# Squares of the scan's output in groups of four chunks, token residues on VectorE alone, and a scale row by fp32r products, in a one-core hybrid layer

## The chip, the core and the metric

The kernel runs on one core of a Trainium2 chip. The metric is the device time of one execution in microseconds. Most executions agree within 0.3%. All arithmetic is fp32 or fp32r (a form of fp32 that TensorE takes in one pass; a value is carried as a rounded high part and a residue, the "low" part).

## What is computed

One layer (DEPTH = 1) over 256 latent tokens (x) and 256 context tokens, width D = 2048:

```python
hx = modulate(rms_norm(x, norm_g[0]), shift0, scale0)     # the same for ctx
zx, xx, bx, cx, dt = project(hx)                          # hx @ w_in, conv, silu
y = d_skip*xx + scan_forward + scan_backward              # Mamba-2 SSD, 64 heads x 64
yx = rms_norm(y * silu(zx), ssm_norm_g) @ w_out           # 4096 -> 2048
x = x + gate * yx
hx = modulate(rms_norm(x, norm_g[1]), shift1, scale1)
y = hier_moe(hx)                                          # top-1 of 4 groups, top-2 of its 8 experts
x = x + gate1 * y
```

The mean of squares inside the norm of `y * silu(z)` needs every one of the 4096 channels of a token; the kernel computes it beside the product with w_out and multiplies the product by its reciprocal root afterwards. The second norm is handled in the same way: routing logits and gathered rows are made from the plain residual stream and scaled later.

## The kernel before, in words

P = 128 partitions. The 4096 channels of y are IC = 32 chunks of 128 channels by L = 256 tokens, in GROUPS = 8 groups of GC = 4 chunks. Each engine has a program of its own, written out by hand, and they meet at counting semaphores (`s_...`).

**Scan.** For each of the eight groups TensorE projects, and VectorE, ScalarE and TensorE do the scan of the group before. The result, as high part and residue, goes to DRAM (`yh_d`, `yl_d`) and comes back by SyncE's queue as `yh` and `yl`, [P, 32, 256], one group a load (`s_yld[g]`).

**Output projection.** 32 tiles of 512 channels by 512 columns of w_out, listed in OTILES (numbered 0 to 31 in the texts), pass in order. SyncE loads a tile into `raw`. ScalarE (L767) makes the high part `whi` in four operations of 512 columns. VectorE (L977, in `out_lo`) makes the residue `wlo` in four operations that each read `raw` and `whi`. TensorE (L1730, in `out_tile`) runs three passes of eight products: `yh` by `whi`, `yl` by `whi`, `yh` by `wlo`. It waits for `s_hi` before the first and for `s_lo` before the third. `whi` and `wlo` have two slots each. `leave(nb)` (L1275) multiplies a finished quarter of the output by the gate; `residual(nb)` (L1283) scales and adds x.

**Squares.** Beside the tiles Pool sums the squares: for each of the 32 chunks it adds `yh` and `yl` (L648), squares the sum in place (L653; L651 for the first) and adds it to the running sum `ysq[:, 1]` (L655), each instruction waiting for the one before by a semaphore. Before tile 25 TensorE waits for `s_yss` to reach 32 and sums over partitions with a product by ones (L1798). Then VectorE (L1304), ScalarE (root, L849) and VectorE (reciprocal, L1309) make the scale of each token.

**Routing.** When the last tile is through (`M_END`), the residual stream `x1` is complete. TensorE turns it (L1782) and makes the logits (L1789). ScalarE makes the squares of x1 (L843), their root (L858), and the high parts `x1h` (L860), token block 1 first. Pool makes the residue `x1l` of block 1 (L666), VectorE that of block 0 (L1394). VectorE makes `rstdB`, the reciprocal root spread over 128 columns (L1327), picks experts (L1350 to L1390), TensorE ranks the tokens (L1823 to L1826), and VectorE writes one-hot rows (L1412, L1415), which say at which of 512 rows, sorted by expert, a token goes. Behind these VectorE computes the block tables (L1418 to L1451).

**Gather.** TensorE lays out the scale of each row, `rstdB` by the one-hot rows in fp32 (L1830), then for each of KC = 16 chunks of the model width, four products of `x1h` and `x1l` by the one-hot rows (L1837, L1838), into banks 4 to 7 in turn. VectorE copies the scale row to `rrow` (L1454) and scales each chunk out of its bank (L1458, `s_xgM`); chunk k of TensorE, from 4 on, waits until VectorE has scaled chunk k - 4. ScalarE adds the shift (L870).

**Experts.** Experts follow in blocks of 64 rows: gate and up products (L1875), down products (L1900), and the weighted rows back to their tokens (L1855). Weights come by SyncE's queue, 12.6 MB an expert, one expert ahead; a tile's load is issued when the tile's last use is through.

Of the kernel before, what the change touches and what calls it, by code (L numbers as in the profile page):

```python
# [22 lines left out]
F32 = mybir.dt.float32  # L23
F32R = mybir.dt.float32r
I32 = mybir.dt.int32
U32 = mybir.dt.uint32
ALU = mybir.AluOpType
# [3 lines left out]
P = 128  # L31
# [26 lines left out]
def build(nc, t):  # L58
# [70 lines left out]
    with ExitStack() as ctx:  # L129
# [84 lines left out]
        ysq = at("ysq", 152, [P, 2, L])  # L214
# [8 lines left out]
        rstdB = at("rstdB", 191, [P, TT, P])  # L223
# [360 lines left out]
        def _(pool):  # L584
# [57 lines left out]
            for k in range(IC):  # L642
                if k % GC == 0:
                    pool.wait_ge(s_yld[k // GC], 32)
                if k > 0:
                    pool.wait_ge(s_yss, k)
                yk = ysq[:, 1 if k == 0 else 0, :]
                pool.tensor_tensor(yk, yh[:, k, :].bitcast(F32), yl[:, k, :].bitcast(F32), ALU.add).then_inc(s_ysum, 1)  # L648
                pool.wait_ge(s_ysum, k + 1)
                if k == 0:  # L650
                    pool.tensor_tensor(yk, yk, yk, ALU.mult).then_inc(s_yss, 1)  # L651
                    continue
                pool.tensor_tensor(yk, yk, yk, ALU.mult).then_inc(s_ysq, 1)  # L653
                pool.wait_ge(s_ysq, k)
                pool.tensor_tensor(ysq[:, 1, :], ysq[:, 1, :], ysq[:, 0, :], ALU.add).then_inc(s_yss, 1)  # L655
# [9 lines left out]
            pool.wait_ge(s_x1h, 1)  # L665
            pool.tensor_tensor(x1l[:, 1, :], x1[:, 1, :], x1h[1][:, :].bitcast(F32), ALU.subtract).then_inc(s_x1l, 1)  # L666
# [4 lines left out]
        def _(act):  # L671
# [183 lines left out]
            square(0, 1536, 2, 6)  # L855
            square(1536, 2048, 6, 7)
            act.wait_ge(s_mean, 4)
            act.activation(rms[:, 6:8], ssq[:, 4:6], ACT.Sqrt).then_inc(s_rms, 1)  # L858
            for tt in range(TT):
                act.activation(x1h[1 - tt][:, :], x1[:, 1 - tt, :], ACT.Copy).then_inc(s_x1h, 1)  # L860
# [29 lines left out]
        def _(dve):  # L890
# [435 lines left out]
            for tt in range(TT):  # L1326
                dve.tensor_scalar(rstdB[:, tt, :], ones[:, :], rstd[:, 6 + tt:7 + tt], None, ALU.mult).then_inc(s_rstd, 1)  # L1327
# [16 lines left out]
            for tt in range(TT):  # L1344
                inc(dve.memset(rt[:, tt, 7, 0:8], NEG))
            dve.wait_ge(s_logit, TT)
# [46 lines left out]
            dve.wait_ge(s_x1h, 2)  # L1393
# [20 lines left out]
            for tt in range(TT):  # L1414
                dve.scalar_tensor_tensor(onehot[:, tt, :], iota_r[:, 0:ROWS], rt[:, tt, 6, 9:10], onehot[:, tt, :].bitcast(F32),  # L1415
                                         ALU.is_equal, ALU.add).then_inc(s_place, 1)

# [35 lines left out]
            dve.wait_ge(s_xg, 1)  # L1453
            dve.tensor_copy(rrow[:, :], banks[1][:, :]).then_inc(s_xgM, 1)  # L1454
            dve.wait_ge(s_xgM, 1)
            for k in range(KC):
                dve.wait_ge(s_xg, k + 2)
# [84 lines left out]
        def _(pe):  # L1542
# [250 lines left out]
            for i in range(NCH, NOT):  # L1793
                if i == OLAST[2] + 2:
                    pe.wait_ge(s_yss, IC)
# [141 lines left out]
```

## Time and profile before

| | us |
|---|---|
| median of 3 runs | 2125.74 (2125.37 to 2130.33) |
| the profiled execution | 2125.82 |
| its span | 2124.3 |
| TensorE busy in the span | 1958.4 (92%) |
| VectorE busy | 1229.8 (58%) |
| ScalarE busy | 496.5 (23%) |
| Pool busy | 153.7 (7%) |
| mean DMA rate | 308 GB/s |

Busy times are those of the profile; "idle before" names the time that an engine stood before an instruction and the one whose end let it go. In the chain of waits each piece is the work, or the wait, that held the end up at that time. PE is TensorE, DVE VectorE, ACT ScalarE, POOL GpSimd, SPq the queue of SyncE. A granted clock of 1.00 is 2.4 GHz, 0.50 is 1.2 GHz.

### The profile page before, as it was taken

What the parts mean: (1) busy time and instruction counts of PE and PEld (TensorE: products, weight loads), DVE (VectorE), ACT (ScalarE), POOL (GpSimd) and SP (SyncE); (2) the same over time, 40 slices, a digit from 0 to 9 for tenths busy, and PEclk for the clock granted to TensorE, in tenths of its full rate; (3) what the DMA queues carried; (4) which work ended last, traced back from release to release, by engine and by line L of the source; (5) the groups of instructions that cost most, each with busy time, mean ns of one, the idle gap of its engine ahead of it and who ended that gap; (6) DMA issues with size and microseconds to landing.
All of it is one profiled execution on the core that took longest, in us unless ns stands there. A gap on an engine that the chain in (4) does not pass through costs nothing.

```text
span 2124.3 us, 27901 instructions
## 1 busy us (share of the span) xinstructions
PE 1958.4 (92%) x10096; PEld 1213.4 (57%) x10097; DVE 1229.8 (58%) x2010; ACT 496.5 (23%) x577; POOL 153.7 (7%) x214
## 2 busy tenths in 40 slices
PE   5778999999999999999987999988999998899897
PEld 2357888888888888877876433333333333333332
DVE  2457898989999998988875433222332232333224
ACT  3233434343434243444443200000000000000000
POOL 0000010101000000002961000000000000000000
PEclk9789999999999999999998999999999999999999
DMA  9958577768686868596745699999999699999996
GB/s 360 317 162 266 173 237 213 240 182 267 183 256 179 255 188 249 174 334 244 257 165 218 275 426 428 425 426 425 427 429 425 255 426 426 425 428 426 425 427 274
DMA packets 293597, 654.10 MB, mean 308 GB/s; under 512 B 13408, under 2 KB 187904, under 8 KB 260912
## 3 DMA queue, kind: packets, MB, share of 16 engines
q1 hardware_dynamic: 284608, 626.86, 79.0%
q0 software_dynamic: 7984, 26.40, 3.8%
q8 instruction: 28, 0.46, 0.1%
q10 hardware_dynamic: 960, 0.23, 0.1%
q14 instruction: 17, 0.14, 0.0%
HBM read 642.81 MB, written 10.65 MB: 308 GB/s over the span
## 4 chain that ended last, share of the span: by engine, by line
DMA 27%; PE 19%; POOL 4%; DVE 1%; issue 1%; SPq 1%; ACT 0%; DVEq 0%; POOLq 0%
DMA wt<-in_moe_w_up 27%; PE bank L1875 13%; PE bank L1730 2%; POOL ysq L648 2%; POOL ysq L655 1%; PE bank L1900 1%; POOL ysq L653 1%; PE bank L1855 1%; SPq L536 1%; PE bank L1837 0%; PE bank L1838 0%; PE bank L1789 0%; PE bank L1782 0%; PE bank L1830 0%; DVE x L1502 0%
## 5 line engine op out<-in xcount | busy, mean ns | idle before, releaser
L1875 PE MATMUL bank<-wt,xe 128*64 128x512 f32 x1984 | 465.2, 624 | 75.8 <-DMA wt<-in_moe_w_up 75.8
L1502 DVE TENSOR_TENSOR x<-x,bank 128x512 f32<-128x512 f32 x256 | 158.5, 682 | 528.4 <-PE bank L1855 528.4
L1623 PE MATMUL bank<-hTh,whi 128*128 128x256 f32 (+1 forms) x1264 | 408.5, 343 | 9.5 <-ACT whi L716 6.6
L1624 PE MATMUL bank<-hTl,whi 128*128 128x256 f32 (+1 forms) x1264 | 401.9, 338 | 0.0
L1875 PEld LDWEIGHTS bank<-wt,xe 128*64 128x64 f32 x1984 | 162.7, 144 | 374.9 <-issue 374.9
L1623 PEld LDWEIGHTS bank<-hTh,whi 128*128 128x128 f32 x1264 | 242.9, 192 | 37.1 <-ACT whi L716 6.8
L1624 PEld LDWEIGHTS bank<-hTl,whi 128*128 128x128 f32 x1264 | 242.8, 192 | 24.1
L1630 PE MATMUL bank<-hTh,wlo 128*128 128x256 f32 (+1 forms) x1264 | 231.3, 336 | 0.9 <-DVE wlo L967 0.9
L1900 PE MATMUL bank<-wt,hdn 128*64 128x512 f32 x1024 | 226.8, 596 | 1.4 <-DVE hdn L1514 1.4
L879 ACT ACTIVATE gsb<-bank 128x512 f32<-128x512 f32 x32 | 19.1, 597 | 828.5 <-PE bank L1875 828.5
L1630 PEld LDWEIGHTS bank<-hTh,wlo 128*128 128x128 f32 x1264 | 196.9, 190 | 25.3 <-DVE wlo L967 1.1
L967 DVE TENSOR_TENSOR wlo<-raw,whi 128x2048 fp32r<-128x2048 f32 x80 | 182.9, 2287 | 30.0 <-ACT whi L716 29.7
L716 ACT ACTIVATE whi<-raw 128x2048 fp32r<-128x2048 f32 x80 | 153.3, 1916 | 166.9 <-DMA raw<-in_ssm_w_in 164.9
L1255 DVE SCALAR_TENSOR_TENSOR arow<-raw,cvec,arow 128x512 f32<-128x512 f32 x240 | 180.2, 751 | 16.9 <-DMA raw<-in_ada_w 9.8
L1900 PEld LDWEIGHTS bank<-wt,hdn 128*64 128x64 f32 x1024 | 70.7, 137 | 153.0 <-issue 127.9
L1855 PE MATMUL bank<-osb,gTb 64*128 64x512 f32 x512 | 138.2, 622 | 1.7 <-DVE osb L1531 1.7
L977 DVE SCALAR_TENSOR_TENSOR wlo<-raw,packs,whi 128x512 fp32r<-128x512 f32 x128 | 113.5, 949 | 33.3 <-ACT whi L767 33.3
L1531 DVE TENSOR_TENSOR osb<-bank,gate_h 128x512 f32<-128x512 f32 x64 | 41.2, 686 | 109.2 <-PE bank L1900 109.2
L767 ACT ACTIVATE whi<-raw,packs 128x512 fp32r<-128x512 f32 x128 | 81.8, 712 | 82.2 <-issue 55.2
L1855 PEld LDWEIGHTS bank<-osb,gTb 64*128 64x128 f32 x512 | 53.5, 185 | 65.4 <-issue 48.2
L1730 PE MATMUL bank<-whi,yh 128*128 128x512 f32 x256 | 66.1, 401 | 3.6 <-ACT whi L767 2.5
L734 ACT ACTIVATE cv<-bank,tapc 128x512 f32<-128x512 f32 (+1 forms) x48 | 35.5, 740 | 139.3 <-PE bank L1630 103.5
(316 smaller groups left out, 1834.8 us busy)
## 6 DMA issues: line engine op xcount, KB each, us to landing
wt<-in_moe_w_gate SPq DMA_DIRECT2D x62, 2048.0 KB, 16.6
wt<-in_moe_w_up SPq DMA_DIRECT2D x62, 2048.0 KB, 21.1
wt<-in_moe_w_down SPq DMA_DIRECT2D x62, 2048.0 KB, 18.5
raw<-in_ssm_w_in SPq DMA_DIRECT2D x80, 1024.0 KB, 5.8
raw<-in_ada_w SPq DMA_DIRECT2D x70, 1024.0 KB, 6.1
raw<-in_ssm_w_out SPq DMA_DIRECT2D x32, 1024.0 KB, 5.1
fr<-in_ada_w SPq DMA_DIRECT2D x26, 1024.0 KB, 12.0
bc<-cum_d POOLq DMA_DIRECT2D x32, 512.0 KB, 5.3
```

The costliest lines, as they stand in the source:

```text
L716: act.activation(whi[:, (n + 1) % 2, :], raw[:, raw_of(pos), :], ACT.Copy).then_inc(s_hi, 1)
L967: dve.tensor_tensor(wlo[:, slot, :], raw_tile, whi[:, slot, :].bitcast(F32), ALU.subtract).then_inc(s_lo, 1)
L977: last = dve.scalar_tensor_tensor(wlo[:, m % 2, cols], raw[:, raw_of(OUT0 + i), cols], ngcol[:, 4 * q + j:4 * q + j + 1], whi[:, m % 2, co ...
L1255: dve.scalar_tensor_tensor(arow[:, :], tile[:, i, :], column, arow[:, :], ALU.mult, ALU.add).then_inc(s_aadd, 1)
L1502: dve.tensor_tensor(x1[:, tt, cols], x1[:, tt, cols], banks[(1, 3, 6, 7)[nb]][:, :], ALU.add).then_inc(s_acc2, 1)
L1623: pe.matmul(bank[:, 0:width], wh[:, k, :], hTh[:, k, 0:width], start=(k == 0), stop=False)
L1624: last = pe.matmul(bank[:, 0:width], wh[:, k, :], hTl[:, k, 0:width], start=False, stop=False)
L1630: last = pe.matmul(bank[:, 0:width], wl[:, k, :], hTh[:, k, 0:width], start=False, stop=(k == KC - 1))
L1730: last = pe.matmul(banks[2 * nb + tt][:, :], a[:, 4 * q + j, P * tt:P * tt + P], ring[:, m % 2, 512 * j:512 * j + 512], start=(q == 0 and ...
L1855: pe.matmul(banks[(1, 3, 6, 7)[nb]][:, :], gTb[rows, P * tt:P * tt + P], osb[rows, nb // 2, :], start=True, stop=True).then_inc(s_cm[nb % ...
L1875: last = pe.matmul(banks[0][SLOTS * h:SLOTS * h + SLOTS, :], rows[:, k, :], wt[2 * q + h][:, FF * i:FF * i + FF], start=(k == 0), stop=(k ...
L1900: last = pe.matmul(banks[4 + nb // 2][SLOTS * h:SLOTS * h + SLOTS, :], hdn[:, f, :], wt[2 * NQ + f // 2][:, D * (f % 2) + 512 * nb:D * (f ...
```

## The change

Four edits, all between the end of the scan and the first expert.

1. Pool's squares are taken over a group of four chunks, 1024 columns, at a time. `ysq` grows to two times 1024 columns. After the eighth group two further additions fold four partial sums into one. TensorE waits for `s_yss` at GROUPS + 2.
2. The residue `x1l` of block 1 moves from Pool to VectorE, ahead of the wait for the logits. ScalarE makes the high part of that block in two pieces, 1536 columns before its second piece of squares and 512 behind the root. Pool's clearing of the end of `xgT` waits for the one-hot rows (`s_place`).
3. The scale row is laid out by four fp32r products, `rstdBh` and `rstdBl` by the one-hot rows, behind chunk 0 of the gather instead of ahead of it.
4. VectorE makes the residue `rstdBl` behind the one-hot rows, ahead of the block tables.

```diff
@@ -211,7 +211,7 @@
         drow = at("drow", 196, [P, HEADS])
         yh = at("yh", 32, [P, IC, L], F32R)
         yl = at("yl", 0, [P, IC, L], F32R)
-        ysq = at("ysq", 152, [P, 2, L])
+        ysq = at("ysq", 152, [P, 2, GC, L])
         a2c = arow[:, 0:ADA2]
         a2row = arow[0:ADA2, P:2 * P]
         gate_b = at("gate_b", 164, [P, D])
@@ -220,7 +220,8 @@
         shift_p = at("shift_p", 190.875, [P, KC])
         rprod = at("rprod", 161, [P, KC, NG + NE])
         rsum = at("rsum", 163.5, [P, NG + NE])
-        rstdB = at("rstdB", 191, [P, TT, P])
+        rstdBh = at("rstdBh", 191, [P, TT, P], F32R)
+        rstdBl = at("rstdBl", 192, [P, TT, P], F32R)
         rrow = at("rrow", 44, [P, ROWS])
         x1 = at("x1", 136, [P, TT, D])
         xg2 = at("xg2", 120, [P, TT, D])
@@ -639,20 +640,24 @@
             for i, dst in ((1, shift_p), (2, scale_p)):
                 pool.dma_start(dst[:, :], mod_d[KC * i:KC * i + KC, :].rearrange("(p a) b -> (p a b)", p=1).rearrange("(p c) -> p c", c=KC)).then_inc(s_modb, 16)
 
-            for k in range(IC):
-                if k % GC == 0:
-                    pool.wait_ge(s_yld[k // GC], 32)
-                if k > 0:
-                    pool.wait_ge(s_yss, k)
-                yk = ysq[:, 1 if k == 0 else 0, :]
-                pool.tensor_tensor(yk, yh[:, k, :].bitcast(F32), yl[:, k, :].bitcast(F32), ALU.add).then_inc(s_ysum, 1)
-                pool.wait_ge(s_ysum, k + 1)
-                if k == 0:
-                    pool.tensor_tensor(yk, yk, yk, ALU.mult).then_inc(s_yss, 1)
+            for g in range(GROUPS):
+                chunks = slice(GC * g, GC * g + GC)
+                pool.wait_ge(s_yld[g], 32)
+                if g > 0:
+                    pool.wait_ge(s_yss, g)
+                part = ysq[:, 1 if g == 0 else 0, :, :]
+                pool.tensor_tensor(part, yh[:, chunks, :].bitcast(F32), yl[:, chunks, :].bitcast(F32), ALU.add).then_inc(s_ysum, 1)
+                pool.wait_ge(s_ysum, g + 1)
+                if g == 0:
+                    pool.tensor_tensor(part, part, part, ALU.mult).then_inc(s_yss, 1)
                     continue
-                pool.tensor_tensor(yk, yk, yk, ALU.mult).then_inc(s_ysq, 1)
-                pool.wait_ge(s_ysq, k)
-                pool.tensor_tensor(ysq[:, 1, :], ysq[:, 1, :], ysq[:, 0, :], ALU.add).then_inc(s_yss, 1)
+                pool.tensor_tensor(part, part, part, ALU.mult).then_inc(s_ysq, 1)
+                pool.wait_ge(s_ysq, g)
+                pool.tensor_tensor(ysq[:, 1, :, :], ysq[:, 1, :, :], part, ALU.add).then_inc(s_yss, 1)
+            pool.wait_ge(s_yss, GROUPS)
+            pool.tensor_tensor(ysq[:, 1, 0:2, :], ysq[:, 1, 0:2, :], ysq[:, 1, 2:4, :], ALU.add).then_inc(s_yss, 1)
+            pool.wait_ge(s_yss, GROUPS + 1)
+            pool.tensor_tensor(ysq[:, 1, 0, :], ysq[:, 1, 0, :], ysq[:, 1, 1, :], ALU.add).then_inc(s_yss, 1)
             pool.wait_ge(s_win, M_END)
             pool.iota(iota_r[:, :], pattern=[[1, RPAD]], base=0, channel_multiplier=0,
                       allow_small_or_imprecise_dtypes=True).then_inc(s_iota, 1)
@@ -662,8 +667,7 @@
                       allow_small_or_imprecise_dtypes=True).then_inc(s_iota, 1)
             pool.affine_select(out=strict[:, :], in_=ones[:, :], compare_op=ALU.is_gt, fill=0.0, base=0,
                                pattern=[[1, P]], channel_multiplier=-1).then_inc(s_iota, 1)
-            pool.wait_ge(s_x1h, 1)
-            pool.tensor_tensor(x1l[:, 1, :], x1[:, 1, :], x1h[1][:, :].bitcast(F32), ALU.subtract).then_inc(s_x1l, 1)
+            pool.wait_ge(s_place, TT)
             pool.memset(xgT[:, :, ROWS:RPAD], 0.0).then_inc(s_iota, 1)
 
 
@@ -853,11 +857,12 @@
                     act.activation(x1T[:, 4 * nb + 2 * h:4 * nb + 2 * h + 2, :], banks[2 * nb + h][:, :].rearrange("p (k t) -> p k t", k=2),
                                    ACT.Copy).then_inc(s_xTA, 1)
             square(0, 1536, 2, 6)
+            act.activation(x1h[1][:, 0:1536], x1[:, 1, 0:1536], ACT.Copy).then_inc(s_x1h, 1)
             square(1536, 2048, 6, 7)
             act.wait_ge(s_mean, 4)
             act.activation(rms[:, 6:8], ssq[:, 4:6], ACT.Sqrt).then_inc(s_rms, 1)
-            for tt in range(TT):
-                act.activation(x1h[1 - tt][:, :], x1[:, 1 - tt, :], ACT.Copy).then_inc(s_x1h, 1)
+            act.activation(x1h[1][:, 1536:2048], x1[:, 1, 1536:2048], ACT.Copy).then_inc(s_x1h, 1)
+            act.activation(x1h[0][:, :], x1[:, 0, :], ACT.Copy).then_inc(s_x1h, 1)
             for tt in range(TT):
                 act.wait_ge(s_gmax, tt + 1)
                 act.activation(rt[:, tt, 3, 0:NG], rt[:, tt, 0, 0:NG], ACT.Exp, bias=rt[:, tt, 2, 8:9],
@@ -1324,7 +1329,7 @@
             dve.reciprocal(rstd[:, 6:8], rms[:, 6:8]).then_inc(s_rstd, 1)
             dve.wait_ge(s_rstd, 3)
             for tt in range(TT):
-                dve.tensor_scalar(rstdB[:, tt, :], ones[:, :], rstd[:, 6 + tt:7 + tt], None, ALU.mult).then_inc(s_rstd, 1)
+                dve.tensor_scalar(rstdBh[:, tt, :], ones[:, :], rstd[:, 6 + tt:7 + tt], None, ALU.mult).then_inc(s_rstd, 1)
 
 
 
@@ -1343,6 +1348,8 @@
             dve.wait_ge(s_win, M_END)
             for tt in range(TT):
                 inc(dve.memset(rt[:, tt, 7, 0:8], NEG))
+            dve.wait_ge(s_x1h, 2)
+            dve.tensor_tensor(x1l[:, 1, :], x1[:, 1, :], x1h[1][:, :].bitcast(F32), ALU.subtract).then_inc(s_x1l, 1)
             dve.wait_ge(s_logit, TT)
             done()
             for tt in range(TT):
@@ -1390,7 +1397,7 @@
                 dve.tensor_tensor(pick[:, tt, 2, :], pick[:, tt, 0, :], pick[:, tt, 1, :], ALU.add).then_inc(s_pick, 1)
             inc(dve.memset(rs[:, T0, :], 1.0))
 
-            dve.wait_ge(s_x1h, 2)
+            dve.wait_ge(s_x1h, 3)
             dve.tensor_tensor(x1l[:, 0, :], x1[:, 0, :], x1h[0][:, :].bitcast(F32), ALU.subtract).then_inc(s_x1l, 1)
 
             dve.wait_ge(s_rank, 1)
@@ -1414,6 +1421,10 @@
             for tt in range(TT):
                 dve.scalar_tensor_tensor(onehot[:, tt, :], iota_r[:, 0:ROWS], rt[:, tt, 6, 9:10], onehot[:, tt, :].bitcast(F32),
                                          ALU.is_equal, ALU.add).then_inc(s_place, 1)
+            dve.wait_ge(s_rstd, 3 + TT)
+            for tt in range(TT):
+                dve.scalar_tensor_tensor(rstdBl[:, tt, :], ones[:, :], rstd[:, 6 + tt:7 + tt], rstdBh[:, tt, :].bitcast(F32),
+                                         ALU.mult, ALU.subtract).then_inc(s_rstd, 1)
 
             ch(dve.tensor_scalar(rs[:, NB, :], rs[:, CNT, :], 0.0, None, ALU.is_gt))
             for q in range(1, L // SLOTS):
@@ -1450,11 +1461,11 @@
             ch(dve.tensor_scalar(rs[:, COL, 1:2], rs[:, COL, 1:2], float(ROWS), None, ALU.min))
             dve.tensor_copy(rs[:, COL, 2:3], rs[:, BEND, NE - 1:NE]).then_inc(s_tabc, 1)
 
-            dve.wait_ge(s_xg, 1)
+            dve.wait_ge(s_xg, 2)
             dve.tensor_copy(rrow[:, :], banks[1][:, :]).then_inc(s_xgM, 1)
             dve.wait_ge(s_xgM, 1)
             for k in range(KC):
-                dve.wait_ge(s_xg, k + 2)
+                dve.wait_ge(s_xg, 2 if k == 0 else k + 2)
                 dve.scalar_tensor_tensor(xgT[:, k, 0:ROWS], banks[4 + k % 4][:, :], scale_p[:, k:k + 1], rrow[:, :],
                                          ALU.mult, ALU.mult).then_inc(s_xgM, 1)
                 if k == 11:
@@ -1792,10 +1803,10 @@
 
             for i in range(NCH, NOT):
                 if i == OLAST[2] + 2:
-                    pe.wait_ge(s_yss, IC)
+                    pe.wait_ge(s_yss, GROUPS + 2)
                     pe.wait_ge(s_x1a, 2)
                     for tt in range(TT):
-                        last = pe.matmul(banks[0][:, tt:tt + 1], ysq[:, 1, P * tt:P * tt + P], ones[:, 0:1], start=True, stop=True)
+                        last = pe.matmul(banks[0][:, tt:tt + 1], ysq[:, 1, 0, P * tt:P * tt + P], ones[:, 0:1], start=True, stop=True)
                     last.then_inc(s_yt, 1)
                     pe.wait_ge(s_rprep, 1)
                     pe.matmul(banks[1][:, 0:NG + NE], ones[:, :], rsum[:, :], start=True, stop=True).then_inc(s_yt, 1)
@@ -1825,10 +1836,6 @@
             pe.matmul(banks[2][:, 2 * NE:3 * NE], ones[:, :], pick[:, 0, 2, :], start=True, stop=False)
             pe.matmul(banks[2][:, 2 * NE:3 * NE], strict[:, :], pick[:, 1, 2, :], start=False, stop=True).then_inc(s_rank, 1)
             pe.wait_ge(s_place, TT)
-            pe.wait_ge(s_rstd, 3 + TT)
-            for tt in range(TT):
-                last = pe.matmul(banks[1][:, :], rstdB[:, tt, :], onehot[:, tt, :].bitcast(F32), start=(tt == 0), stop=(tt == TT - 1))
-            last.then_inc(s_xg, 1)
             pe.wait_ge(s_x1l, TT)
             for k in range(KC):
                 if k >= 4:
@@ -1837,6 +1844,12 @@
                     pe.matmul(banks[4 + k % 4][:, :], x1h[tt][:, k:D:KC], onehot[:, tt, :], start=(tt == 0), stop=False)
                     last = pe.matmul(banks[4 + k % 4][:, :], x1l[:, tt, k:D:KC], onehot[:, tt, :], start=False, stop=(tt == TT - 1))
                 last.then_inc(s_xg, 1)
+                if k == 0:
+                    pe.wait_ge(s_rstd, 3 + 2 * TT)
+                    for tt in range(TT):
+                        pe.matmul(banks[1][:, :], rstdBh[:, tt, :], onehot[:, tt, :], start=(tt == 0), stop=False)
+                        last = pe.matmul(banks[1][:, :], rstdBl[:, tt, :], onehot[:, tt, :], start=False, stop=(tt == TT - 1))
+                    last.then_inc(s_xg, 1)
                 if k == 7:
                     pe.wait_ge(s_tabc, 1)
                     for i, col in enumerate((0, 1, 2, 5, 6, 7)):
```

Pool, behind the last store of the scan's output; L648 and L649 are the addition of high part and residue, before and after. Of before, the first rows of 94:

```order
L648 TENSOR_TENSOR ysq<-yh,yl 128x256
L651 TENSOR_TENSOR ysq<-ysq 128x256
L648 TENSOR_TENSOR ysq<-yh,yl 128x256
L653 TENSOR_TENSOR ysq<-ysq 128x256
L655 TENSOR_TENSOR ysq<-ysq 128x256
```

Of the change, the last rows:

```order
L649 TENSOR_TENSOR ysq<-yh,yl 128x1024
L654 TENSOR_TENSOR ysq<-ysq 128x1024
L656 TENSOR_TENSOR ysq<-ysq 128x1024
L658 TENSOR_TENSOR ysq<-ysq 128x512
L660 TENSOR_TENSOR ysq<-ysq 128x256
L662 IOTA iota_r 128x576
L664 IOTA iota_e 128x32
L666 IOTA iota_g 128x32
L668 AFFINE_SELECT strict<-ones 128x128
L671 MEMSET xgT 128x16x64
```

The 94 instructions of 256 columns are now 23 of 1024 and two that fold; the residue of the token rows, which stood between the triangle and the MEMSET, is gone from Pool.

VectorE, from the reciprocal root to the logits (the operations L1357 and L1359 read them), of the change:

```order
L1329 RECIPROCAL rstd<-rms 128x2
L1332 TENSOR_SCALAR rstdBh<-ones,rstd 128x128 x2
L1350 MEMSET rt 128x8 x2
L1352 TENSOR_TENSOR x1l<-x_99,x1h_115 128x2048
L1357 SCALAR_TENSOR_TENSOR rt<-bank,rstd,rbias 128x4
L1359 SCALAR_TENSOR_TENSOR rt<-bank,rstd,rbias 128x36
```

L1352 is new in this place; the rest stood there before.

TensorE, from the ranks of the tokens into the gather, of the change:

```order
L1837 MATMUL bank<-pick,strict 128x32
L1844 MATMUL bank<-onehot,x1h_114 128x512
L1845 MATMUL bank<-onehot,x1l 128x512
L1844 MATMUL bank<-onehot,x1h_115 128x512
L1845 MATMUL bank<-onehot,x1l 128x512
L1850 MATMUL bank<-onehot,rstdBh 128x512
L1851 MATMUL bank<-onehot,rstdBl 128x512
L1850 MATMUL bank<-onehot,rstdBh 128x512
L1851 MATMUL bank<-onehot,rstdBl 128x512
L1844 MATMUL bank<-onehot,x1h_114 128x512
```

Before, two fp32 products of `rstdB` (L1830) stood between the ranks and chunk 0.

## Rows read from the trace of the kernel before

**Rows 1.** The page: the chain that ended last, by engine and by line.

```profile
DMA 27%; PE 19%; POOL 4%; DVE 1%; issue 1%; SPq 1%; ACT 0%; DVEq 0%; POOLq 0%
```

**Rows 2.** The chain in order of time: start us, us, what.

```profile
1184.65 13.95 PE bank L1875 x64
...
1224.18 20.70 DMA wt<-in_moe_w_up
```

**Rows 3.** Who waited for whom, 1085 to 1200 us: total, times, longest.

```profile
PE bank L1798 <- POOL ysq L655: 6.3, 1, 6.3
```

**Rows 4.** Windows: busy time (instructions), granted clock PEclk, DMA share, GB/s.

```profile
1091.20:1097.40 6.20, 0.00 (x0) 0.00 (x0) 0.74 (x2) 0.00 (x0) 5.57 (x9) 0.80 0.48 169
1097.40:1100.00 2.60, 2.54 (x9) 2.35 (x10) 0.35 (x2) 1.29 (x3) 0.01 (x1) 0.50 0.00 0
```

**Rows 5.** Timeline of Pool and VectorE behind the logits: start us, us, engine, line.

```profile
1148.41 4.51 POOL L666 TENSOR_TENSOR x1l<-x,x1h 128x2048 fp32r<-128x2048 f32 x1 [6.02 <-ACT x1h L860]
1149.56 0.22 DVE L1350 SCALAR_TENSOR_TENSOR rt<-bank,rstd,rbias 128x4 f32<-128x4 f32 x1 [2.29 <-PE bank L1789]
1151.20 1.77 DVE L1368 SCALAR_TENSOR_TENSOR rt<-iota_g,rt 128x32 f32<-128x32 f32 x1
1152.86 0.94 POOL L667 MEMSET xgT<- 128x1024 f32 x1
1152.89 0.95 DVE L1369 TENSOR_SCALAR rt<-iota_g,rt 128x32 f32<-128x32 f32 x1
1155.31 0.24 DVE L1386 TENSOR_SCALAR pick<-iota_e,rt 128x32 f32<-128x32 f32 x1
1156.27 2.25 DVE L1394 TENSOR_TENSOR x1l<-x,x1h 128x2048 fp32r<-128x2048 f32 x1
```

**Rows 6.** VectorE's residue L977, singly: tile 9's first, two beside Pool, four alone.

```profile
999.59 0.91 DVE L977 SCALAR_TENSOR_TENSOR wlo<-raw,packs,whi 128x512 fp32r<-128x512 f32 x1 [2.08 <-ACT whi L767]
...
1016.69 1.22 DVE L977 SCALAR_TENSOR_TENSOR wlo<-raw,packs,whi 128x512 fp32r<-128x512 f32 x1
1017.84 1.23 DVE L977 SCALAR_TENSOR_TENSOR wlo<-raw,packs,whi 128x512 fp32r<-128x512 f32 x1
...
1101.39 2.74 DVE L977 SCALAR_TENSOR_TENSOR wlo<-raw,packs,whi 128x512 fp32r<-128x512 f32 x4 [2.21 <-ACT whi L767]
```

**Rows 7.** Pool's squares: three beside residues, the last three alone.

```profile
1017.44 1.07 POOL L648 TENSOR_TENSOR ysq<-yh,yl 128x256 f32<-128x256 f32 x1
1018.59 0.94 POOL L653 TENSOR_TENSOR ysq<-ysq 128x256 f32<-128x256 f32 x1
1019.61 1.07 POOL L655 TENSOR_TENSOR ysq<-ysq 128x256 f32<-128x256 f32 x1
...
1095.19 0.72 POOL L648 TENSOR_TENSOR ysq<-yh,yl 128x256 f32<-128x256 f32 x1
1095.99 0.61 POOL L653 TENSOR_TENSOR ysq<-ysq 128x256 f32<-128x256 f32 x1
1096.68 0.72 POOL L655 TENSOR_TENSOR ysq<-ysq 128x256 f32<-128x256 f32 x1
```

**Rows 8.** Timeline of TensorE: tile 14, and the first pass behind the wait.

```profile
1031.19 1.98 PE L1730 MATMUL bank<-whi,yh 128*128 128x512 f32 x8
...
1034.82 1.98 PE L1730 MATMUL bank<-wlo,yh 128*128 128x512 f32 x8
...
1098.76 3.48 PE L1730 MATMUL bank<-whi,yh 128*128 128x512 f32 x8
```

**Rows 9.** The chain in order of time at the gather.

```profile
1170.64 0.23 PE bank L1837
```

**Rows 10.** Timeline of VectorE from the block tables into the gather.

```profile
1163.06 0.17 DVE L1418 TENSOR_SCALAR rs<-rs 128x32 f32<-128x32 f32 x1
...
1168.20 0.68 DVE L1454 COPY rrow<-bank 128x512 f32<-128x512 f32 x1
1168.92 3.46 DVE L1458 SCALAR_TENSOR_TENSOR xgT<-bank,scale_p,rrow 128x512 f32<-128x512 f32 x5
```

## The prediction

> **What bounds the kernel now.** I read the page first, then the chain of waits, then the timeline of each engine around the places of the edits. The page says that DMA and TensorE share the path: the chain that ended last lies 27% on the experts' weights and 19% on TensorE, and 4% on Pool, at the lines of the squares [rows 1]. In order of time the chain shows where these stand [rows 2]. Up to about 1184 us the path runs over engines: the output projection (L1730), the residual, the routing, the gather. From the first expert's products at 1184.65 us on, the next experts' loads follow one after another, and the chain shows waits of some 20 us for each of them. The loads of the second expert are issued when half of the first expert is through, so whatever moves 1184.65 us moves the end by the same amount. All terms below are therefore counted as shifts of that point.
>
> Two things in that stretch belong to the change. TensorE stops before the product L1798 for 6.3 us, waiting for Pool's last addition [rows 3]. It does so at a cost beyond the wait: the granted clock fell to 0.50, the 1.2 GHz level [rows 4], so the first eight products of the tile behind took 3.48 us where those of tile 14 take 1.98 [rows 8]. Second, VectorE stands from 1151.20 to 1152.97 in one 32-column operation, and three more end together at 1153.84, against 0.24 us for such an operation later [rows 5].
>
> **What Pool's instructions do to VectorE.** This is the step on which the sign hangs. Rows 5 show a 2048-column Pool subtraction from 1148.41 to 1152.92, and the VectorE operation with two SBUF inputs (L1368) starting at 1151.20 and ending within 0.05 us of the Pool instruction. Operations that read PSUM and one SBUF tensor ran undisturbed while the same Pool instruction was on. So a Pool tensor operation keeps a two-input VectorE operation out, and for 1.77 us at least: until it ends, as far as this row shows. VectorE's residue L977, which makes `wlo` for each tile of the output projection, is of that kind (`raw` and `whi`, both SBUF). Alone four of them take 2.74 us, 0.67 each. Beside the squares it starts every 1.15 us next to an addition and every 1.02 us next to a square, exactly one residue to one Pool instruction, and Pool's own start to start lengthens to the same 1.15 and 1.02 us from 0.80 and 0.69 alone [rows 6, 7]. They take turns, one for one. A projection tile needs four residues per 5.44 us of TensorE [rows 8], and four turns of 1.1 us just fit. That is why the present kernel loses nothing there.
>
> **Part 1, squares by four chunks.** 94 Pool instructions of 256 columns become 23 of 1024 and two small ones. The columns stay the same (about 24,000), so only the fixed parts go. The turn of Pool grows by four while VectorE's does not. Size of a turn: from 256 columns (0.73 us alone) to 2048 (4.51 us) it is 3.78 us for 1792 columns, 2.11 ns each [rows 5, 7], so 0.54 us of the 1.15 us turn is Pool's and 0.60 VectorE's; beside a square 1.02 - 0.60 leaves 0.42 us. Times four: 2.16 us for an addition, 1.70 for a square. Now count turns. The residues of tile 9 start at 999.59 us [rows 6], Pool's first addition 0.3 us later. Up to the end of tile 14 there are 24 residues, and 23 Pool instructions fall between them (15 additions, 8 squares): 15 x 2.76 + 8 x 2.30 = 59.8 us. The 24th residue starts at 1059.4 and ends 0.75 us later at 1060.15; TensorE's last pass of that tile adds 1.81 us: 1061.9. Before, it ended at 1036.63 [rows 8]. **+25.3 us.** After it Pool has only two small additions left (ends near 1062 instead of 1097.4), four residues again take 2.7 us, and TensorE goes on at 5.44 us a tile; nothing is won back since the projection is TensorE's own bound there.
>
> By the same count Pool is done long before TensorE reaches L1798 (near 1117), so the wait goes: **-6.3**, and the cold restart behind it: 3.48 - 1.98 = **-1.5**. What was behind the wait is not late: `rsum` is made at tile 22 and the first exit multiplication earlier. On the other side, in the stalled stretch TensorE stands 10.4 - 5.44 = 5 us in every tile, and after 6.2 us of standing the mean clock of the stretch was 0.80, that is 3.7 us full and the rest at half [rows 4]. So the last stalled pass runs at half clock, for another 1.81 us, and some 0.3 of the next tile with it: **+2.1** (between 0 and 2.5; the first passes behind the old wait lost 1.5). Nobody queued behind `wlo` changes that: ScalarE's `whi` and the loads of `raw` wait for residues two and three tiles back and stay ahead.
>
> What a page says of the square: the Trainium skill (GPSIMD Engine Reference, Elementwise, side-by-side cycle accounting) gives about 2.6 cycles an element for any two-input operation at 1.2 GHz, which would be an estimated 2.2 us for a 1024-column square too; by that the sum would be some 4 us higher than by the rows.
>
> **Part 2, residue of token row 1 on VectorE.** Pool's 4.51 us leave the stretch behind the logits, and VectorE gets 2.25 us (as L1394 [rows 5]). Its input is ready early: ScalarE copies 1536 columns while it waits for the last quarter of x1, and only 512 behind the root. VectorE idles 2.29 us before L1350, for the logits [rows 5], so 2.25 us just fit: 0 (up to +0.2). The four operations that were held (1151.20 to 1153.84) need 0.7 us instead of 2.7, at the 0.24 of L1386 overlapped: **-2.0**. The clearing of `xgT` on Pool now comes behind the placement. It holds single-input VectorE operations (L1369 ended with it at 1153.8), so L1418 there may wait up to 0.94 us, 0.5 taken, partly under the two new `rstdBl` operations (0.4 us).
>
> **Part 3, scale row by fp32r products.** Before, TensorE makes L1830 ahead of the gather and reaches its chunk 4 at 1170.64 [rows 9]; a product takes 0.23 to 0.24 us there and twice that at half clock. Now some eight products at half clock and twelve at 0.24, from 1161.2 on (1163.2 less the 2.0 above), bring it there near 1168. But chunk 4 also needs VectorE's first product: table operations (1163.06 to 1168.20, 5.1 us, now from 1161.06), plus 0.4 for `rstdBl`, plus 0.5, then the copy of 0.72 and one product of 0.69 [rows 10]: 1168.5 us. From there on TensorE's four products a chunk, 0.94 us, set the pace as before. 1168.5 - 1170.64 = -2.1, which holds part 2's gain within it: parts 2 and 3 together **-2.1** (between -3.0 and -1.2).
>
> **The sum.** +25.3 + 2.1 - 6.3 - 1.5 - 2.1 = +17.5 us. The profiled execution took 2125.82 us (span 2124.3), next to the median of 2125.74: 2143.3 us, slower by 0.8%.
>
> **Rivals.**
> A, squares as dear as additions: each of the 8 holds the port 2.16 us: 8 x 0.46 = +3.7, 2147.0 us. For it: both read two operands. Against it: the square is shorter alone (0.61 to 0.73) and in turns. The page named above is this case.
> B, no loss at VectorE: Pool's long instruction does not hold VectorE out for its length, or VectorE passes its four residues in one go (2.7 us, then one wait of about 2.2 fits in 5.44). Then only the gains stand: -6.3 - 1.5 - 2.1 = -9.9, 2115.9 us. Against it: L1368 was held 1.77 us, and no place in rows 6 and 7 shows two residues for one Pool instruction while both had work. It decides from the point where four residues and their waits take less than 5.44 us.
> C, two residues per turn: 23 turns of 2.0 + 1.27 us are 75 us, in which VectorE makes 11.5 tiles at 6.5 us; the lag is 11.5 x 1.1 less the 3.9 us by which it leads now, near +9, and the gains cancel it: about 2125 us. Possible because VectorE's operations overlap by 0.08 us and a longer Pool gap might let a second in; the rows show none.
> That the change does not do what it says has no room: the shapes are written out.
>
> **How the numbers follow.** Forecast 0.68, A 0.15, B 0.10, C 0.07. Within the forecast the hold of an addition is at least the 1.77 us shown and at most half of the long subtraction, 2.25: with squares in proportion that is 8.3 us less or 1.8 more; with the clock term and the routing term at their ends, and A above, 2132 to 2152 us. Left out are B and C, 0.17. A measurement of this kernel can tell about 0.3% (6.4 us) from no change. B is faster (0.10), C the same (0.06 with its own spread), the rest slower (0.84).
>
> **What would show it.** In the profile of the changed kernel: Pool's additions at 2.3 us alone and about 2.7 beside residues; L982's residues starting 2.3 to 2.8 us apart, 24 of them between 999.6 and 1060 us, each ending with a Pool instruction; TensorE waiting some 5 us in each of tiles 10 to 14, its releaser VectorE's `wlo`; Pool done near 1062 us; no wait before L1809; the projection ending near 1160 instead of 1141 us; the first expert near 1202. I am wrong if the residues come in runs of four (B), in pairs (C), or if Pool's instructions are much shorter than 2 us; the routing part is wrong if the held operations still take over 1 us, or if VectorE's `rrow` starts more than 6.5 us after the one-hot rows.

## The result and the profile after

The changed kernel takes 2143.77 us (median of 4 runs, 2141.90 to 2145.81) against 2126.59 us before (4 runs), a ratio of 1.0071 with a 95% interval of 1.0058 to 1.0085: 17.2 us slower, where 2143.3 was forecast. The profiled execution of the change was the slowest of its four, 2145.81 us with a span of 2144.3 us; against the profile of before its span is 20.0 us longer and the first expert starts 20.1 us later, so what lies behind that point moved as a whole. The terms below are read from this pair.

The page's chain has lost Pool, which had 4% of the span, and VectorE in it has grown from 1% to 4% [rows 1], 3% of them at `wlo`.

```profile
DMA 27%; PE 21%; DVE 4%; issue 1%; SPq 1%; ACT 0%; DVEq 0%
```

The waits between 995 and 1225 us name the new wait: TensorE stood six times, 20.3 us in all, for VectorE's `wlo`, up to 4.9 us at a time (who waits, for whom, us, times, longest). Pool's own wait is now 100 us long: it had finished at 1062.0 us. The wait before the product by ones [rows 3] is gone.

```profile
POOL iota_r L662 <- PE bank L1741: 100.2, 1, 100.2
...
PE bank L1741 <- DVE wlo L982: 20.3, 6, 4.9
```

Residues and Pool instructions one by one, in order of time (start us, us, engine, line), of a stretch in which both had work all the time:

```profile
1014.93 2.23 POOL L654 TENSOR_TENSOR ysq<-ysq 128x1024 f32<-128x1024 f32 x1
1015.33 2.38 DVE L982 SCALAR_TENSOR_TENSOR wlo<-raw,packs,whi 128x512 fp32r<-128x512 f32 x1
1017.23 2.67 POOL L656 TENSOR_TENSOR ysq<-ysq 128x1024 f32<-128x1024 f32 x1
1017.63 2.82 DVE L982 SCALAR_TENSOR_TENSOR wlo<-raw,packs,whi 128x512 fp32r<-128x512 f32 x1
1020.04 2.64 POOL L649 TENSOR_TENSOR ysq<-yh,yl 128x1024 f32<-128x1024 f32 x1
1020.37 2.86 DVE L982 SCALAR_TENSOR_TENSOR wlo<-raw,packs,whi 128x512 fp32r<-128x512 f32 x1
...
1059.28 1.59 POOL L658 TENSOR_TENSOR ysq<-ysq 128x512 f32<-128x512 f32 x1
1059.67 1.75 DVE L982 SCALAR_TENSOR_TENSOR wlo<-raw,packs,whi 128x512 fp32r<-128x512 f32 x1
```

What to look at is the starts. Pool's square starts at 1014.93 and its addition at 1017.23, and the residues at 1015.33 and 1017.63: a turn of 2.30 us with a square, and of 2.74 to 2.81 us with an addition (up to 2.82 in the whole stretch, and 3.21 for the very first, which began at 999.09). Both engines have the same beat, and there is one residue to each Pool instruction, as there was with the short ones [rows 6, 7]. The recorded length of a residue, 2.4 to 2.9 us, is mostly waiting; alone it is 0.75. It ends 0.55 us behind the Pool instruction that holds it (1019.90 and 1020.45 us). The trace records the waiting as busy time, so VectorE looks full in this stretch while it is held.

What TensorE made of it (timeline; in brackets the idle time before), and the granted clock of two of the stretches (windows, columns as in rows 4):

```profile
1020.50 3.78 PE L1741 MATMUL bank<-wlo,yh 128*128 128x512 f32 x8 [4.94 <-DVE wlo L982]
...
1031.14 2.14 PE L1741 MATMUL bank<-wlo,yh 128*128 128x512 f32 x8 [2.23 <-DVE wlo L982]
...
1061.47 3.78 PE L1741 MATMUL bank<-wlo,yh 128*128 128x512 f32 x8 [3.79 <-DVE wlo L982]
1065.05 3.01 PE L1741 MATMUL bank<-whi,yh 128*128 128x512 f32 x8
...
1120.51 0.50 PE L1809 MATMUL bank<-ones,ysq 128*128 128x1 f32 x4
...
1162.01 2.76 PE L1800 MATMUL bank<-rw,x1T 128*128 128x36 f32 x24
```

```profile
1015.60:1020.50 4.90, 0.00 (x0) 0.00 (x0) 4.90 (x3) 0.00 (x0) 4.68 (x3) 0.89 0.00 0
1020.50:1026.90 6.40, 6.40 (x16) 5.06 (x17) 6.40 (x3) 2.56 (x4) 6.24 (x3) 0.55 0.80 282
```

After 4.9 us of standing the clock was down, and the pass behind it took 3.78 us instead of 1.98. In this profile the passes behind stands of 2.2 to 2.6 us took 2.11 to 2.14 us (at 1009.83, 1031.14 and 1051.94); that this is no rule is shown by e1 and e5 below. The last stall ends at 1061.47 with the 24th residue; from 1071.55 on each tile takes 5.44 us as before. The product by ones comes at 1120.51 without a wait, in 0.50 us instead of 1.01, and the projection ends at 1162.01 (before 1141.04).

### The profile page after: what moved, and what is told of

It is laid out like the page before. It is cut to its first block, busy times and chain, and to the rows that moved or that the text cites. A ratio compares the mean times of both kernels' runs of the same rounds, so it can differ in the third digit from the quotient of the medians.

```text
span 2144.3 us, 27834 instructions
## 1 busy us (share of the span) xinstructions
PE 1962.0 (91%) x10096; PEld 1216.1 (57%) x10097; DVE 1250.3 (58%) x2013; ACT 496.1 (23%) x578; POOL 119.9 (6%) x143
## 4 chain that ended last, share of the span: by engine, by line
DMA 27%; PE 21%; DVE 4%; issue 1%; SPq 1%; ACT 0%; DVEq 0%
DMA wt<-in_moe_w_up 27%; PE bank L1888 13%; PE bank L1741 5%; DVE wlo L982 3%; PE bank L1913 1%; PE bank L1868 1%; SPq L537 1%; PE bank L1844 0%; PE bank L1845 0%; PE bank L1800 0%; PE bank L1793 0%; DVE x L1513 0%; PE bank L1902 0%; PE bank L1895 0%; PE bank L1693 0%
## 5 line engine op out<-in xcount | busy, mean ns | idle before, releaser
L1260 DVE SCALAR_TENSOR_TENSOR arow<-raw,cvec,arow 128x512 f32<-128x512 f32 x240 | 180.2, 751 | 17.4 <-DMA raw<-in_ada_w 10.3
L982 DVE SCALAR_TENSOR_TENSOR wlo<-raw,packs,whi 128x512 fp32r<-128x512 f32 x128 | 133.8, 1111 | 40.8 <-ACT whi L771 39.8
L1741 PE MATMUL bank<-wlo,yh 128*128 128x512 f32 x256 | 69.2, 416 | 20.4 <-DVE wlo L982 20.3
```

What stands on the lines that cost most here:

```text
L982: last = dve.scalar_tensor_tensor(wlo[:, m % 2, cols], raw[:, raw_of(OUT0 + i), cols], ngcol[:, 4 * q + j:4 * q + j + 1], whi[:, m % 2, co ...
L1260: dve.scalar_tensor_tensor(arow[:, :], tile[:, i, :], column, arow[:, :], ALU.mult, ALU.add).then_inc(s_aadd, 1)
L1741: last = pe.matmul(banks[2 * nb + tt][:, :], a[:, 4 * q + j, P * tt:P * tt + P], ring[:, m % 2, 512 * j:512 * j + 512], start=(q == 0 and ...
```

## Where 20 us come from

Each row is the shift against the profile of before, by the starts in the two timelines.

| step | forecast | measured |
|---|---|---|
| third pass of tile 14 starts (1034.82, now 1061.47) | +25.3 | +26.7 |
| half clock in that pass and the next tile (to 1071.55) | +2.1 | +2.8 |
| the wait at the product by ones | -6.3 | -6.4 |
| the cold restart behind it (to the end of the projection) | -1.5 | -2.1 |
| from there to the first expert's products (1204.75) | -2.1 | -0.9 |
| sum | +17.5 | +20.1 |

In the routing, the held operations are free: VectorE's timeline shows L1375 at 0.25 us where L1368 took 1.77 [rows 5].

```profile
1172.83 0.25 DVE L1375 SCALAR_TENSOR_TENSOR rt<-iota_g,rt 128x32 f32<-128x32 f32 x1
1173.00 0.23 DVE L1376 TENSOR_SCALAR rt<-iota_g,rt 128x32 f32<-128x32 f32 x1
...
1182.72 0.61 DVE L1426 SCALAR_TENSOR_TENSOR rstdBl<-ones,rstd,rstdBh 128x128 fp32r<-128x128 f32 x2
1183.25 0.60 DVE L1429 TENSOR_SCALAR rs<-rs 128x32 f32<-128x32 f32 x1
...
1188.83 0.68 DVE L1465 COPY rrow<-bank 128x512 f32<-128x512 f32 x1
```

L1429, an operation with one SBUF input, took 0.60 us beside Pool's clearing of `xgT` (1182.86 to 1183.81) where L1418 took 0.17 [rows 10]; in e6, where the clearing comes earlier, it takes 0.18 again. From the end of the one-hot rows to `rrow` it is now 6.0 us instead of 5.1, as costed (0.9).

## The experiments

Eight kernels were run. "Before" in each comparison is the kernel before on the same chip (2126.99 us for e1 to e4, 2127.22 us for e5 to e8).

### e1: the squares alone

The kernel before with part 1 of the change and nothing else.

```diff
-        ysq = at("ysq", 152, [P, 2, L])
+        ysq = at("ysq", 152, [P, 2, GC, L])
-            for k in range(IC):
...
+            for g in range(GROUPS):
+                chunks = slice(GC * g, GC * g + GC)
...
-                    pe.wait_ge(s_yss, IC)
+                    pe.wait_ge(s_yss, GROUPS + 2)
```

> The kernel before with part 1 alone (squares over four chunks). Theory (turns: one residue of VectorE for one Pool instruction, so long Pool instructions starve the residues): the whole loss and a little more, since the other parts gained 0.9 us: 2144 to 2146 us, the projection ends near 1162 us. Rival (the loss comes from the residue of the token rows or the new products in VectorE's and TensorE's programs): near 2126 us.

Measured: 2148.32 us, ratio 1.0093 (1.0079 to 1.0107), 21.3 us slower. The projection ends at 1161.14 us and TensorE stands 18.8 us for `wlo`. The whole loss is in this part. It is 2 us above the range expected; 1.2 us lie between the projection and the first expert in its profile (44.77 us against 43.61), 0.6 of them at the logits, which took 5.18 us at a clock of 0.86. Where the rest lies is not shown. The first stand, 2.52 us, was followed here by a pass of 3.41 us at a mean clock of 0.56, where in the profile of the change a stand of 2.55 us was followed by one of 2.11 us at 1.00.

### e2: the other parts alone

```diff
-        ysq = at("ysq", 152, [P, 2, GC, L])
+        ysq = at("ysq", 152, [P, 2, L])
-            for g in range(GROUPS):
-                chunks = slice(GC * g, GC * g + GC)
...
+            for k in range(IC):
+                if k % GC == 0:
+                    pool.wait_ge(s_yld[k // GC], 32)
...
```

> The changed kernel with its squares chunk by chunk again (parts 2 and 3 alone). Theory: the wait of 6.3 us at the product by ones is back, the projection ends at 1141 us as before, and the first expert starts 0.5 to 2 us earlier than before: 2124.5 to 2126 us. Rival: these parts carry the loss: over 2135 us.

Measured: 2124.41 us, ratio 0.9992 (0.9982 to 1.0003), no difference that this measurement can tell by itself. Its trace tells it: the wait is back, and from the end of the projection to the first expert it takes 42.09 us against 43.61 before, 1.5 us less. The first expert itself starts only 0.3 us earlier than before, not 0.5 to 2 us, since in this profile the projection ended at 1142.24 us, 1.2 us later.

```profile
PE bank L1805 <- POOL ysq L656: 6.3, 1, 6.3
```

### e3: two chunks at a time

```diff
-        ysq = at("ysq", 152, [P, 2, GC, L])
+        ysq = at("ysq", 152, [P, 2, 2, L])
-            for g in range(GROUPS):
-                chunks = slice(GC * g, GC * g + GC)
-                pool.wait_ge(s_yld[g], 32)
+            for g in range(IC // 2):
+                chunks = slice(2 * g, 2 * g + 2)
+                if g % 2 == 0:
+                    pool.wait_ge(s_yld[g // 2], 32)
```

> The changed kernel with squares over two chunks (512 columns). Theory: a turn is 0.60 us of VectorE and 1.08 (addition) or 0.85 (square) of Pool, so four residues take 6.4 us against TensorE's 5.44; over 12 tiles that is 11.5 less a lead of 3.9, 7.6 us, and the gains at the product by ones (about 7.5) and in the routing (0.9) cancel it: 2124 to 2128 us, Pool done near 1076 us. Rival (loss in proportion to the saved instructions, or a fixed cost of any larger instruction): half of the loss or more, over 2134 us.

One folding addition is left instead of two. Measured: 2127.17 us, ratio 0.9996 (0.9987 to 1.0005). Pool's turns are 1.70 us with an addition and 1.45 with a square, and it is done at 1076.5 us:

```profile
1041.78 1.62 POOL L650 TENSOR_TENSOR ysq<-yh,yl 128x512 f32<-128x512 f32 x1
1043.47 1.37 POOL L655 TENSOR_TENSOR ysq<-ysq 128x512 f32<-128x512 f32 x1
1044.92 1.61 POOL L657 TENSOR_TENSOR ysq<-ysq 128x512 f32<-128x512 f32 x1
...
1075.47 1.07 POOL L659 TENSOR_TENSOR ysq<-ysq 128x256 f32<-128x256 f32 x1
```

TensorE stood nine times for `wlo`, 7.9 us in all; before it did not, in the change 20.3 us. Four turns of the mean length take 4.4 us with 256 columns, 6.5 with 512 and 10.5 with 1024, against the 5.44 us of a tile: the loss sets in where they exceed it. By the starts of the third passes the stretch lost 10.7 us and not the 7.6 expected: the expectation left out the two multiplications by the gate (`leave`), which stand twice between VectorE's residues there (1.27 us each, the residues around them 2.9 us apart instead of 1.7); they make some 2.4 of the 3.1 us. The wait at the product by ones (6.4 us), the cold restart behind it (2.1) and the routing (1.2) give 9.7 of the 10.7 back.

### e4: Pool only writes

Every addition and square of Pool becomes a fill of 2048 columns, which leaves the squares out and makes the scale of the scan's output a constant. Tokens then go to other experts, so the time of the whole says nothing.

```diff
-                pool.tensor_tensor(part, yh[:, chunks, :].bitcast(F32), yl[:, chunks, :].bitcast(F32), ALU.add).then_inc(s_ysum, 1)
+                pool.memset(ysq[:, :, :, :], 1.0).then_inc(s_ysum, 1)
...
```

> The changed kernel with Pool's additions and squares replaced by fills of the same tile of 2048 columns, so that Pool only writes; this leaves the squares out, and the scale of the scan's output is a constant. To be read by the trace up to the end of the projection. If what holds the residue is Pool's reading of SBUF: residues start 0.67 us apart, TensorE has no waits, the projection ends near 1133 us. Rival (any Pool instruction holds VectorE out for its length, near 1.9 us here): residues 2.4 us apart, the projection ends near 1155 us or later.

Measured, from the timelines of Pool and VectorE:

```profile
1004.68 1.81 POOL L653 MEMSET ysq<- 128x2048 f32 x1
1006.55 1.81 POOL L655 MEMSET ysq<- 128x2048 f32 x1
...
1004.40 2.74 DVE L981 SCALAR_TENSOR_TENSOR wlo<-raw,packs,whi 128x512 fp32r<-128x512 f32 x4 [2.99 <-ACT whi L770]
```

Pool ran 1.81 us instructions back to back, and the four residues took the 2.74 us that they take alone (40 of them, 743 to 754 ns); TensorE had no wait for `wlo` and the projection ended at 1131.6 us. So length alone does not hold the residues, and neither does Pool's writing: what holds them is something that the additions and squares do and the fills do not. The Trainium skill (SBUF — State Buffer, Who interferes with whom) names it: a VectorE instruction with two SBUF inputs contends with a GpSimd instruction that reads SBUF and not with one that only writes. By the Trainium skill (SBUF — State Buffer, Summary: rules for kernel authors) the second of the two to issue is blocked until the first is done. The traces agree, with 2.3 to 2.8 us a turn against 0.67. They do not separate reading from computing, since a fill does neither. Nor is a fill harmless to every operation: the clearing of `xgT`, a fill too, held L1429 with its one input (above).

### e5: the same squares, asked for one tile later

The kernel before, with TensorE's product by ones moved by one tile of the projection, and with it what hangs on it: the mean, the root, the reciprocal and the first three residual steps.

```diff
-                if i == OLAST[2] + 2:
+                if i == OLAST[2] + 3:
                     pe.wait_ge(s_yss, IC)
...
-                if i == OLAST[2] + 2:
+                if i == OLAST[2] + 3:
                     act.wait_ge(s_mean, 2)
```

> The kernel before with the product by ones (and what hangs on it: the root, the reciprocal, the three residual steps) one tile later; Pool's instructions as before. Theory: the port is full in that stretch (Pool and the residues together), so Pool ends at 1097.4 us as before, but TensorE then does tile 25 instead of waiting: 0.8 us of wait instead of 6.3 and no cold restart: 2119 to 2121 us. Rival (the wait only hides another, such as the gate or the residual steps): 2125 us or more.

Measured: 2121.95 us, ratio 0.9972 (0.9963 to 0.9982), 5.3 us faster and 1 us above the range expected. The wait, 6.3 us before, is 2.4 us and not the 0.8 expected: Pool ends at 1099.3 us and not at 1097.4, because tile 26's residues now take turns with it where VectorE had nothing to do before. That Pool would end as before was wrong: giving TensorE work gave VectorE work, and VectorE and Pool take turns. The cold restart did not go either: the eight products behind the stand of 2.4 us took 3.48 us, as before.

```profile
1099.32 0.61 PE L1798 MATMUL bank<-ones,ysq 128*128 128x1 f32 x4 [2.44 <-POOL ysq L655]
...
1100.01 3.48 PE L1730 MATMUL bank<-whi,yh 128*128 128x512 f32 x8
```

### e6: with the routing edits

e5 with parts 2 and 3 of the change, with `rstdBl` made right behind `x1l` ahead of the logits' wait, and without Pool's wait for `s_place` ahead of the clearing.

```diff
-            pool.wait_ge(s_place, TT)
             pool.memset(xgT[:, :, ROWS:RPAD], 0.0).then_inc(s_iota, 1)
...
             dve.tensor_tensor(x1l[:, 1, :], x1[:, 1, :], x1h[1][:, :].bitcast(F32), ALU.subtract).then_inc(s_x1l, 1)
+            dve.wait_ge(s_rstd, 3 + TT)
+            for tt in range(TT):
+                dve.scalar_tensor_tensor(rstdBl[:, tt, :], ones[:, :], rstd[:, 6 + tt:7 + tt], rstdBh[:, tt, :].bitcast(F32),
+                                         ALU.mult, ALU.subtract).then_inc(s_rstd, 1)
```

> The one before it with parts 2 and 3 of the change, the clearing of xgT right behind the triangle, and the residue of the scale spread in the idle time ahead of the logits. Theory: another 1.5 us for parts 2 and 3 as in the run with these alone, and 1.1 us for the two operations that stood ahead of the block tables: 2116.5 to 2119 us. Rival (TensorE's product rate bounds the gather): 1.5 us at most, 2119 us.

Measured: 2120.12 us, ratio 0.9962 (0.9949 to 0.9974), 1 us above the range expected, and its interval overlaps that of e5. Counted from e5's median the rival's 1.5 us give 2120.45. By the profiles the projection to the first expert takes 41.62 us (e5 44.75, before 43.61; in e5 the logits took 5.20 us at a clock of 0.86, which is 0.65 of it). `rrow` starts 5.1 us behind the one-hot rows again, as costed. From the end of the logits to the first expert it is 33.0 us against 33.6 in e2, so 0.6 of the 1.1 us arrive, and the two medians do not show them.

### e7: squares on ScalarE

Pool keeps the additions, 63 of 256 columns; ScalarE squares 1024 columns at a time in seven gaps of its loop and once ahead of it. The kernel is otherwise that of before.

```diff
+            def square_group(g):
+                b = 1 + GC * (g % 2)
+                act.wait_ge(s_ysum, GC * g + GC)
+                act.activation(ysq[:, b:b + GC, :], ysq[:, b:b + GC, :], ACT.Square).then_inc(s_ysq, 1)
+
+            square_group(0)
             for i in range(NCH + 1, NOT):
                 out_hi(i)
+                if i in SQUARE_AT:
+                    square_group(SQUARE_AT[i])
```

> The kernel before with Pool's 32 squares moved to ScalarE, 1024 columns at a time, in its idle time between the high parts; Pool keeps 63 additions of 256 columns. Theory: ScalarE has a port of its own, Pool needs 63 turns of 1.15 us, 72 us, done by about 1080 us, residues stay 1.15 us apart and TensorE at 5.44 us a tile; the wait and the cold restart go: 2118 to 2120 us. Rival (ScalarE's high parts get late and TensorE waits for them): over 2124 us.

Measured: 2117.93 us, ratio 0.9951 (0.9938 to 0.9964), 9.3 us faster than before and a little under the expected range. Pool ends at 1076.7 us, TensorE has no wait, and a square of 1024 columns costs ScalarE 1.05 us in time that it had:

```profile
1019.57 2.56 ACT L777 ACTIVATE whi<-raw,packs 128x512 fp32r<-128x512 f32 x4 [2.88 <-issue]
...
1022.04 1.05 ACT L858 ACTIVATE ysq<-ysq 128x1024 f32<-128x1024 f32 x1
...
1072.18 4.47 POOL L658 TENSOR_TENSOR ysq<-ysq 128x256 f32<-128x256 f32 x4 [6.18 <-ACT ysq L858]
```

### e8: both

The edits of e7 and the routing edits of e6.

> Squares on ScalarE together with the routing edits of the kernel with the later wait. Theory: both gains, 2115.5 to 2118 us. Rival: 2118 us or more, if the routing edits bring only 1.5 us or less.

Measured: 2115.51 us, ratio 0.9941 (0.9928 to 0.9953), 11.7 us faster than before, where the change is 17.2 slower: it beats both kernels. It ends its projection at 1131.53 us and starts the first expert at 1173.23.

## Why the prediction was right, and where its terms were off

**The sign and the mechanism.** The forecast rested on turns, one residue to one Pool instruction, and on the size of a turn growing with Pool's columns only. The forecast turns were 2.76 us with an addition and 2.30 with a square, measured 2.74 to 2.82 (the first 3.21) and 2.30. e1 puts the whole loss on this part, e3 shows where it begins, e4 that it hangs on what Pool's instruction does and not on its length. Rival B (VectorE passes its four residues) and rival C (two a turn) are refuted by the timeline. Rival A (squares as dear as additions) is too: a turn with a square is 0.5 us shorter than one with an addition. The Trainium skill (GPSIMD Engine Reference, Elementwise, side-by-side cycle accounting) states about 2.6 cycles an element for two inputs, an estimated 2.2 us for 1024 columns at its 1.2 GHz. The additions agree with it (a turn of 2.78 on average less the 0.60 that the prediction gives to VectorE), the squares do not (2.30 less 0.60 is 1.7).

**Two signs that did not come.** The prediction had TensorE standing some 5 us in each of tiles 10 to 14. In tiles 9 to 14 it stood 2.6, 4.9, 2.2, 4.4, 2.4 and 3.8 us. The residues do set the pace that was forecast (the third passes start 10.3 us apart on average), but behind a long stand the next two passes ran at the lower clock, and so filled part of the time in which TensorE would have stood next. Such slow passes cost nothing as long as another stall follows; only those behind the last one count. That tile 14's stand was one of the long ones is what makes the clock term real, and the prediction, which took all of them for alike, had this by luck. Nor did each residue end with a Pool instruction: it ended 0.55 us behind one.

**Terms that were too small.** The third pass of tile 14 began 1.3 us later than forecast, although this profile's tiles ran 0.5 us ahead at tile 9. 23 turns took 60.6 us (999.09 to 1059.67) and not 59.8, the first of them alone 3.21 instead of 2.76, and the 24th residue, forecast to run alone in 0.75 us, was held by the first folding addition and took 1.75. The forecast's count stopped at 23 Pool instructions; two more follow. (Before, Pool ran 32 + 32 + 31 = 95 instructions of 256 columns, not 94; no term hangs on it.) The half clock cost 2.8 us instead of 2.1, the tile behind the stalled pass losing 1.1 and not 0.3. On the other side the end of the cold restart gave 2.1 and not 1.5, since the products by ones ran cold too (1.01 us, now 0.50).

**The routing term was too large**, -2.1 against -0.9, outside the bounds that I gave (-3.0 to -1.2). The held operations gave what was forecast: from the end of the logits to the start of the gather it is 11.7 us instead of 13.7. Two things were missing. The logits took 5.22 us instead of 4.55 (the 40 products L1800), at a granted clock of 0.85, which cost 0.7. And TensorE's chunk 4, which had to wait 0.8 us for VectorE, resumed with a product that held up the next one for 0.44 us instead of 0.24, which cost 0.2. The other 0.3 us are spread over smaller pieces. Without the logits' clock, in e2, the same parts gave -1.5.

**The size at the end.** By medians 17.2 us against 17.5 forecast; by the pair of profiles 20.1. The near agreement of the medians is luck: in the pair of profiles the loss was 2.1 us larger than forecast by tile 16, the gain in the routing 1.2 smaller and the gains between them 0.7 larger, which leaves the forecast 2.6 us short, and the profiled execution lay 2 us above its median. What makes up those 2 us can't be read: only one execution was profiled.

## What to carry to other kernels

## What the runs showed that was not expected

The same logits, 40 products behind the last turn of x1, ran at different granted clocks in different executions, although the projection ahead of them had ended at 1.00 each time (in e4 and e7 the clock fell in the last products just ahead of them). Windows of three runs (span, TensorE busy, ..., clock, DMA share, GB/s), of the kernel before, the change and e7:

```profile
1145.00:1149.50 4.50, 4.50 (x42) 4.40 (x40) 1.93 (x9) 3.18 (x3) 1.09 (x1) 1.00 0.97 413
```

```profile
1166.00:1171.20 5.20, 5.16 (x41) 5.01 (x40) 4.11 (x11) 3.94 (x6) 0.00 (x0) 0.85 0.98 417
```

```profile
1137.40:1146.00 8.60, 8.60 (x42) 8.50 (x40) 1.91 (x9) 5.08 (x4) 5.21 (x2) 0.50 1.00 426
```

They took 4.55, 5.22 and 8.58 us; in the other profiles 4.55 (e2), 4.59 (e8), 4.71 (e6), 4.89 (e3), 5.18 (e1), 5.20 (e5) and 8.58 (e4). In e7 that is 4 us on the path of a single execution, as much as an edit here, while e8 with nearly the same program had a clock of 0.98. TensorE was busy throughout by the records. What lets the clock fall at this place in one execution and not in another stays open; it is a reason to read the stages of a profile, and not to compare two profiles by their spans.
